# A chunk mask applied by a rank-8 matmul that opens each score bank, in place of an addition on VectorE in PSUM

### Which function is being tuned?

```python
key_chunk = jnp.arange(S) // CHUNK            # S = 512, CHUNK = 64
def block(args):                              # 128 query rows
    qi, qc = args
    s = jnp.einsum('bqhmd,bkhmd->bhmqk', qi, k)
    mask = key_chunk[None, :] <= qc[:, None]
    s = jnp.where(mask, s, -jnp.inf)
    p = jax.nn.softmax(s, axis=-1)
    attn = p[:, :, 0] - lam * p[:, :, 1]
    return jnp.einsum('bhqk,bkhe->bqhe', attn, v)
```

### What does the change do?

The mask is written as a product of rank 8: `unseen[c, row]` is the mask of a row for chunk c (0 or -1e30), and the other factor is 1 where a key lies in chunk c. The first is read from the same masks array, one column per chunk, transposed by the load, 2 x 1024 single numbers; the second is made by GpSimd after its last split. VectorE copies both to fp32r. In each step an fp32r matmul of 8 rows by 128x512 opens each of the two banks, the score product is added to it, and VectorE's addition is gone.

```diff
--- before.py
+++ after.py
@@ -522,7 +522,8 @@
         sqw, qn, q_beside = over(at_second, ("sqw", [P, KT, W]), ("qn", [P, HEADS, W]),
                                  ("q_beside", [P, HEADS, 32]))
         v2_sq = at("v2_sq", [P, D], F32, at_sq + 4096)
-        masks = at("masks", [P, 2, S], F32, at_sq)
+        unseen_in = at("unseen_in", [NCH, 2 * P + S], F32, at_conv)
+        unseen = at("unseen", [NCH, 2 * P + S], F32R, at_sq)
         keys = at("keys", [P, HEADS, S], F32, at_kf)
         own_states = at("own_states", [P, 4, 2, 256], F32, at_kt)
         zw, ow_gla, ow_diff = over(at_conv + 4 * 2 * S, ("zw", [P, KT, W]), ("ow_gla", [P, HEADS, W]),
@@ -858,7 +859,10 @@
 
 
             sp.wait_ge(w_h, KT)
-            sp.dma_start(masks[:], ins["masks"]).then_inc(tables_in, 16)
+            for which in range(2):
+                sp.dma_start(unseen_in[:, which * P:which * P + P],
+                             ins["masks"][:, which, 0:S:CHUNK].rearrange("r c -> c r"),
+                             allow_slow_non_contiguous=True).then_inc(tables_in, 16)
             for n in range(MASK_LOAD + 1, len(stream)):
                 ring_load(n)
             for half, ks in enumerate(K_HALVES):
@@ -963,6 +967,15 @@
                             split(size, i, chunk, plain, u,
                                   counts=2 if L_UNITS * n + 2 * i + u + 1 == SKIPPED else 1)
                     plain += c1 - c0
+
+            in_chunk = unseen_in[:, 2 * P:2 * P + S]
+            nc.gpsimd.memset(in_chunk, 1.0).then_inc(pool_step, 1)
+            pool.wait_ge(pool_step, 17)
+            nc.gpsimd.affine_select(out=in_chunk, in_=in_chunk, compare_op=ALU.is_ge, fill=0.0, base=0,
+                                    pattern=[[1, S]], channel_multiplier=-CHUNK).then_inc(pool_step, 1)
+            pool.wait_ge(pool_step, 18)
+            nc.gpsimd.affine_select(out=in_chunk, in_=in_chunk, compare_op=ALU.is_ge, fill=0.0, base=CHUNK - 1,
+                                    pattern=[[-1, S]], channel_multiplier=CHUNK).then_inc(pool_step, 1)
 
         N_CONST = 10
 
@@ -2087,14 +2100,16 @@
                 bank = score_bank(s)
                 if s >= 2:
                     pe.wait_ge(attn_ready, STEPS + s - 1)
+                of_rows = slice(s // HEADS * P, s // HEADS * P + P)
                 for m in range(2):
                     rows = slice(DK * m, DK * m + DK)
+                    nc.tensor.matmul(ps[:, bank + m], unseen[:, of_rows], unseen[:, 2 * P:2 * P + S], start=True, stop=False)
                     if s < HEADS:
-                        last = nc.tensor.matmul(ps[:, bank + m], qn[rows, s, 1:P + 1], keys[rows, s], start=True, stop=True)
+                        last = nc.tensor.matmul(ps[:, bank + m], qn[rows, s, 1:P + 1], keys[rows, s], start=False, stop=True)
                     else:
                         for h in range(HEADS):
                             last = nc.tensor.matmul(ps[32 * h:32 * h + 32, bank + m], q_beside[rows, h], keys[rows, h],
-                                                    start=True, stop=True)
+                                                    start=False, stop=True)
                     last.then_inc(scores, 1)
 
             def window_turn(s):
@@ -2309,7 +2324,7 @@
                     continue
                 if j == SGU_FIRST:
                     pe.wait_ge(v_normed, 1)
-                    pe.wait_ge(tables_in, 48)
+                    pe.wait_ge(tables_in, 64)
                 for i in range(2):
                     m = 2 * (j - SGU_FIRST) + i
                     if m >= 2:
@@ -2778,6 +2793,9 @@
             select(flat(own_states, 3, 4), [(b, flat(states, 2 * b + 2, 2 * b + 3)) for b in range(TB - 1)])
             dve.sem_inc(picked, 1)
 
+            dve.wait_ge(tables_in, 32)
+            dve.wait_ge(pool_step, 19)
+            link(nc.vector.tensor_copy(unseen[:], unseen_in[:]))
             link(nc.vector.memset(q_beside[:], 0.0))
             dve.wait_ge(q_root, 2)
             link(nc.vector.reciprocal(rn[:], rn[:]))
@@ -2793,7 +2811,6 @@
                 bank = score_bank(s)
                 dve.wait_ge(scores, 2 * (STEPS + s + 1))
                 both = ps[:, bank:bank + 2]
-                link(nc.vector.tensor_tensor(both, both, masks[:, s // HEADS].unsqueeze(1).to_broadcast([P, 2, S]), ALU.add))
                 link(nc.vector.tensor_reduce(smax[:, s % 2], both, AX_X, ALU.max))
                 nc.vector.tensor_scalar(nbias[:, s % 2], smax[:, s % 2], -1.0, None, ALU.mult).then_inc(bias_ready, 1)
 
@@ -2816,7 +2833,6 @@
                 nc.vector.tensor_tensor(mixw[:, HEADS * g + h], ow[g][:, h], zw[:, HEADS * g + h], ALU.mult
                                         ).then_inc(o_normed, 1)
 
-            dve.wait_ge(tables_in, 16)
             window_biases(0)
             for s in range(1, HEADS + 1):
                 window_biases(s)
@@ -2948,7 +2964,7 @@
                                                         scalar=conv2_w[:, j, tap:tap + 1], in1=cv_own[:, j],
                                                         op0=ALU.mult, op1=ALU.add))
                 if j == SGU_FIRST:
-                    dve.wait_ge(tables_in, 48)
+                    dve.wait_ge(tables_in, 64)
                 for i in range(2 if SGU_FIRST <= j < SGU_FIRST + KT // 2 else 0):
                     m = 2 * (j - SGU_FIRST) + i
                     dve.wait_ge(sgu_mm, m + 1)
```

### What does the profiler show before the change?

How to read it: one execution, slowest core, us unless ns; L and a number is a source line. 1 busy time by engine, 2 the same in 40 slices (tenths; PEclk the granted TensorE clock), 3 DMA queues, 4 the chain that set the end, 5 groups by cost and what they waited for, 6 DMA issues and landing times.

```text
span 800.3 us, 13423 instructions; the slowest of 8 cores (794.3 to 800.3 us)
## 1 busy us (share of the span) xinstructions
PE 753.6 (94%) x5551; PEld 617.3 (77%) x5551; DVE 375.3 (47%) x704; ACT 276.7 (35%) x491; POOL 144.6 (18%) x78
## 2 busy tenths in 40 slices
PE   3799999999999999989999989999999999999985
PEld 3466677777788877868779778999999889776753
DVE  2366672668766656868346856000011325443311
ACT  4143444457677445564524542000100220111101
POOL 2122254225661354222400000000000000000000
PEclk9899999999999999999999999999999999999999
DMA  8977720343402158153107999999999899999994
GB/s 240 320 248 228 254 65 41 106 146 118 158 1 106 39 187 280 49 183 135 51 1 253 341 356 320 335 336 328 341 351 285 256 320 332 327 344 342 346 317 170
DMA packets 35432, 179.17 MB, mean 224 GB/s; under 512 B 4998, under 2 KB 6156, under 8 KB 18732
## 3 DMA queue, kind: packets, MB, share of 16 engines
q1 hardware_dynamic: 31692, 165.70, 62.1%
q10 hardware_dynamic: 3680, 12.62, 5.0%
HBM read 178.04 MB, written 0.26 MB: 223 GB/s over the span
## 4 chain that ended last, share of the span: by engine, by line
PE 72%; DMA 11%; DVE 6%; SPq 4%; ACT 3%; issue 2%; POOL 2%; ACTq 0%; DVEq 0%; POOLq 0%
PE ps L1694 16%; PE ps L2259 10%; PE ps L1784 5%; PE ps L1786 5%; PE ps L2204 5%; PE ps L1785 5%; DMA ring<-ffn_out_stream 4%; SPq L756 3%; DMA gate_w<-w_ada 3%; PE ps L1528 3%; PE ps L1529 2%; PE ps L1530 2%; DMA ada_w<-w_ada 2%; PE ps L2215 2%; DMA raw_both<-layer_stream 2%
## 5 line engine op out<-in xcount | busy, mean ns | idle before, releaser
L1694 PE MATMUL ps<-hq,ring 128*128 128x130 f32 (+1 forms) x1184 | 134.9, 275 | 0.2 <-DVE hq L2846 0.2
L1694 PEld LDWEIGHTS ps<-hq,ring 128*128 128x128 f32 x1184 | 133.6, 190 | 1.4 <-ACT rn L1386 0.8
L928 POOL TENSOR_TENSOR wl_both<-raw_both,wh_both 128x1024 fp32r<-128x1024 f32 x31 | 76.3, 2477 | 139.3 <-ACT wh_both L1170 76.6
L1784 PE MATMUL ps<-wh_both,xh 128*128 128x512 f32 x192 | 78.7, 410 | 0.6 <-POOL wl_both L928 0.6
L1786 PE MATMUL ps<-wl_both,xh 128*128 128x512 f32 x192 | 75.2, 392 | 0.0
L1785 PE MATMUL ps<-wh_both,xl 128*128 128x512 f32 x192 | 74.9, 390 | 0.0
L2259 PE MATMUL ps<-ring,h_own 128*64 128x256 f32 x608 | 72.2, 380 | 0.6 <-issue 0.6
L906 POOL TENSOR_TENSOR wl_both<-raw_both,wh_both 128x1024 fp32r<-128x1024 f32 x18 | 45.0, 2523 | 95.1 <-ACT wh_both L991 91.1
L2259 PEld LDWEIGHTS ps<-ring,h_own 128*64 128x64 f32 x608 | 42.8, 137 | 16.0 <-issue 1.0
L1528 PE MATMUL ps<-xh,wh_both 128*128 128x512 f32 x112 | 45.8, 409 | 1.6 <-ACT u_in L1148 1.0
L2638 DVE SCALAR_TENSOR_TENSOR conv<-u_in,conv_w,conv 128x512 f32<-128x512 f32 x42 | 45.8, 1091 | 1.5
(11 more groups left out here) (388 smaller groups left out, 1297.7 us busy)
## 6 DMA issues: line engine op xcount, KB each, us to landing
ring<-ffn_in_stream SPq DMA_DIRECT2D x44, 1024.0 KB, 24.7
ring<-own_stream SPq DMA_DIRECT2D x28, 1024.0 KB, 13.4
raw_both<-layer_stream SPq DMA_DIRECT2D x25, 1024.0 KB, 8.8
ring<-mixer_stream SPq DMA_DIRECT2D x12, 1024.0 KB, 7.0
ring<-layer_stream SPq DMA_DIRECT2D x11, 1024.0 KB, 10.8
ring<-ffn_out_stream SPq DMA_DIRECT2D x10, 1024.0 KB, 33.7
ada_w<-w_ada SPq DMA_DIRECT2D x16, 512.0 KB, 15.8
ada_late<-w_ada ACTq DMA_DIRECT2D x16, 512.0 KB, 8.1
```

What stands on the lines that cost most here:

```text
L928: last = nc.gpsimd.tensor_tensor(wl_both[:, :, cols], raw_both[:, :, cols], wh_both[:, :, cols].bitcast(F32), ALU.subtract)
L1694: last = nc.tensor.matmul(ps[:, bank + t, 0:width], wt[:, at_:at_ + P], src(k), start=(k == 0), stop=(k == KT - 1))
L1784: nc.tensor.matmul(dst, xh[:, k, cols], wh_both[:, :, w], start=(k == 0), stop=False)
```

### How long did it take before?

| | before |
|---|---|
| time, median of 3 | 802.69 us (802.12 to 803.05) |
| the profiled execution | 802.04 us, span 800.3 us on core 3, the slowest |
| spans of the eight cores | 794.3 to 800.3 us |
| TensorE (PE) busy | 753.6 us, 94% |
| VectorE (DVE) busy | 375.3 us, 47% |
| ScalarE (ACT) busy | 276.7 us, 35% |
| chain that ended last | PE 72%, DMA 11%, DVE 6% |
| the mask's addition, five times | 1222 to 1233 ns each, 443.8 to 465.6 us |
| the mask's load (512 KB) | issued at 370.8 us, landed in 10.0 us |

### Did it help?

The kernel now needs 1.3% more time.

The ratio of the kernel after to the kernel before is 1.0134, 95% interval 1.0117 to 1.015: about 813.4 us, 10.8 us slower. In some executions, of every kernel here, some cores ran at a lower clock for long stretches; the ratios leave those out, and the one profile taken of such an execution, of the kernel with the mask filled up to 64 rows, is read in the loop alone, where all eight cores had the full clock.

What follows compares the result with a forecast made beforehand. TensorE was to set the pace after the change: 0.55 us late after scores 0 and 1, plus 3.6 us for steps 2 to 4, less idle time, leaves 2.4 us (1.6 at 1.0 a step); forecast 804.7 us, range 802.4 to 806.3.

Steps and rivals of the forecast that it cites:

- The path: Core 3's layer 1 attention loop: five mask additions on VectorE's chain go, but TensorE, only 0.23 us behind, sets the pace.
- the price of a step on TensorE: Each attention step: six records at 0.39 us, about 2.3 us against 1.13 us, so 1.0 to 1.2 us more.
- the forecast's own sum: Attention loop: scores 0 and 1 end 0.55 us late, steps 2 to 4 add 3.6 us, less idle time: 2.4 us.
- TensorE's idle time that the forecast counted: Idle gaps of TensorE in the loop, 0.26, 1.23 and 0.23 us, said to swallow part of the added work.
- 1.0 us more a step: Low end of TensorE's added cost per attention step; the forecast said it leaves a loss of 1.6 us.
- The reason that was given: Score halves overlap on different array rows; a mask product on rows the first half also uses should part them.
- What was to cost nothing: fp32r copy falls into VectorE's 2.92 us wait, GpSimd has ended its splits, mask load has some 60 us: no cost.
- the 6.1 us that VectorE was spared: Five mask additions on VectorE in the attention loop, the first 1.25 us, removed: some 6.1 us that look like path.
- The other side: Rival: mask products overlap score products, a step costs TensorE only 0.4 us, about 801.8 us; no chance of its own given.

### Why was the prediction too small?

The forecast was 804.7 us (802.4 to 806.3); the change took about 813.4 us, a ratio of 1.0134. The direction was right, the size was not.

The main cause: a mask product of 8 rows, put between score products of 64 rows, changes the shape of the array's tile (the rows and columns that a product takes) before every product, so that none of the four products of a step overlaps with its neighbour. A step then takes 2.95 us of TensorE instead of 1.06 us. On the slowest core some 6.0 us of the loss are this alone, and some 4.8 us a lower clock of TensorE that came with it. With the mask filled up with zeros to 64 rows, in the same order, a step took 1.29 us, and the kernel's ratio was 0.9995; with the order alone changed, both masks and then both scores, 1.71 us and 0.9994. With the second half's mask on rows that the first half doesn't use, but still 8 of them, it stayed at 2.96 us and 1.0125. "The loop" below is the time from the first product of the first step to the output product.

1. *The path.* The forecast said that TensorE was only just behind VectorE, with 0.23 us of idle time ahead of the output product, and would set the pace after the change. That held: on a core with the full clock VectorE then waits 4.13 us for the first scores and 2.60 us for the second, against 2.35 us and nothing before.
2. *The step that failed: the price of a step on TensorE.* The forecast took six records at 0.39 us, 2.3 us a step and so 1.2 us more than before; it was 1.89 us more. 0.39 us is the mean duration of an fp32r record, not what a product takes from its neighbours: in a stream such products follow each other by 0.23 us, and one that stands alone took 0.43 us. A score half alone took 1.05 us, not twice 0.39. With 2.95 us the forecast's own sum is: scores 0 and 1 with the head sums 6.97 us (2 x 2.95 + 1.07), where VectorE began the second maximum 5.13 us after the first score before, so 1.84 us late; steps 2, 3 and 4 with 1.89, 1.89 and 1.78 us (2.95 and 2.84 less 1.06); less the 1.72 us of TensorE's idle time that the forecast counted. That is 5.7 us, so 808.4 us, above the range before the clock is counted. Measured in the loop, on the cores that kept the full clock: 33.41 us less 27.44 us, 6.0 us. (With 1.0 us more a step the forecast's terms give 1.4 us, not the 1.6 us that it names; this changes nothing.)
3. *The reason that was given.* I put the loss of overlap down to the rows that the first half's product and the next mask share. That the products part was right, but by luck as far as the reason goes: the run with separate rows of 8 lost as much, the run with 64 rows did not. It is the change of the tile's height. The Trainium skill states it (TensorEngine Tiling (Array Packing), Key Properties): changing the tiling mode, not just the tile, drains TensorE. The runs here agree, with 2.96 us against 1.29 us a step.
4. *The term that was missing.* The granted clock stands nowhere in the forecast's sum. On six of eight cores it fell to 1.2 GHz within the loop, after TensorE had run products of 8 and of 64 rows one at a time without a pause; on core 4 for 10.2 us in all. The loop took these cores 36.7 to 39.8 us, the two others 33.41 us. The core that ended last, core 4, took 38.19 us, 10.75 us more than the 27.44 us of before, of which 6.0 us are the parted products and 4.8 us the clock; from there to the end it took as long as before (329.7 us). That 10.75 us is so near to the measured 10.8 us is in part chance. Where the loop begins within a core's span differs by some 5 us from core to core and from execution to execution: before, it was 437.85 to 442.50 us. Core 4's span grew by 16.3 us in all (795.0 to 811.3), 5.0 of them ahead of the first changed instruction, the mask's load, issued at 367.57 and 372.58 us; the slowest cores of the two executions, core 3 before and core 4 after, began the loop at 442.50 and 443.44 us. The loss of the clock follows from the first cause: with the same products in the other order, no core fell below 1.00 in the loop. The Trainium skill (TensorE: Matmul & The Clock Gate, What's actually happening) says that the gate goes by how busy TensorE has recently been. Here it fell while the records show TensorE busy for all of 10 us, with 0.67 granted on average.
5. *What was to cost nothing* (the scattered load, GpSimd's pattern, the copy) cost nothing: with the mask products left out and all else kept, the ratio to the kernel before was 0.9967, about 2.7 us less. The same run shows what the change had to win: 2.73 us in the loop of the 6.1 us that VectorE was spared.
6. *The other side.* The forecast's rival was a step that costs only 0.4 us more and an end at 801.8 us, 0.9 us earlier. With the mask filled up to 64 rows four of five steps cost 0.23 us more, and the fifth, still parted, 1.77 us; the loop became 0.23 us shorter (27.21 us), and the ratio of 0.9995 (0.9981 to 1.0008) is no gain clear of the noise. So the price was within reach, the gain is not shown.

Three things are not settled. What keeps the clock up on two cores of eight, with the same program, is one; which property of the parted products lets it fall is another. The third is the change of width, shown only by the fifth step. That mixing fp32r with fp32 in a bank costs nothing of its own is shown for steps 0 to 3 by the 1.29 us, 0.23 us more than the scores alone, as much as an fp32r product takes in a stream.

### What carries over to other kernels?

Before a small product is put between products that share the array, compare the tile of each, rows and columns: give it their height, filled up with zeros if need be (1.29 us a step here), or issue all small ones together (1.71 us); as it stood it was 2.95 us. Price it by what such a product takes from its neighbours in the trace, alone and in a stream, not by the mean duration of its record. Where the engine on the path hands work to one that is only 0.23 us behind it, the second one's new work decides the result.

### What was not expected of the hardware?

- An 8-row product between 64-row products ended the overlap of the two halves even where the halves shared no row and wrote different banks: 2.96 us a step, against 1.29 us with 64 rows throughout. With 64 rows throughout and the width going from 128 to 32 columns and back, in the fifth step, the products stood alone as well: 2.83 us, where the scores of that step took 1.09 us together before.
- The clock fell while TensorE had no idle time: one core was granted 0.67 in a stretch with 10.00 of 10 us busy. It fell on six cores of eight in both kernels whose products stood alone; in the profiles of the four others no core fell below 1.00 between 440 and 480 us.
- 2048 single numbers read across the rows of the mask kept SyncE's queue for 5.9 to 7.2 us (two issues, eight cores), where the load of 512 KB took 0.33 to 0.42 us to issue, and delayed nothing: from that issue to the first product of the scores it was 70.2 to 71.8 us on the eight cores, before and after.
